# A decoder layer on eight cores: own-row slabs behind whole units, and row slabs in pairs

**Profile.** How to read it: one execution, slowest core, us unless ns; L and a number is a source line. 1 busy time by engine, 2 the same in 40 slices (tenths; PEclk the granted TensorE clock), 3 DMA queues, 4 the chain that set the end, 5 groups by cost and what they waited for, 6 DMA issues and landing times.

```text
span 486.8 us, 6661 instructions; the slowest of 8 cores (480.0 to 486.8 us)
## 1 busy us (share of the span) xinstructions
PE 465.0 (96%) x2233; PEld 272.0 (56%) x2233; DVE 187.1 (38%) x220; ACT 181.1 (37%) x229; POOL 55.9 (11%) x73
## 2 busy tenths in 40 slices
PE   6799999999999999999999999999999999999764
PEld 5687565555655556555556587536888853333110
DVE  2994647576855624154117121861221012011202
ACT  4971257557576545035034111653233110001100
POOL 1484023132330320000000000000000000000000
PEclk9999999999999999999999999999999999999999
DMA  7999998998998999999999997999999879999993
GB/s 212 308 287 334 314 290 289 326 303 249 303 323 280 292 304 290 321 341 345 311 330 345 347 302 243 342 313 349 333 322 329 303 211 315 283 338 344 341 323 135
DMA packets 41952, 148.15 MB, mean 304 GB/s; under 512 B 4672, under 2 KB 6080, under 8 KB 41920
## 3 DMA queue, kind: packets, MB, share of 16 engines
q1 hardware_dynamic: 41056, 146.94, 93.3%
q10 hardware_dynamic: 864, 0.79, 0.6%
HBM read 147.19 MB, written 0.52 MB: 303 GB/s over the span
## 4 chain that ended last, share of the span: by engine, by line
PE 84%; SPq 7%; DMA 5%; ACT 1%; DVE 1%; issue 1%; DVEq 0%; ACTq 0%
PE bank L843 30%; PE bank L833 13%; PE bank L835 12%; PE bank L834 12%; SPq L736 7%; DMA ring_stages<-w_slabs 4%; PE bank L855 3%; PE bank L868 3%; PE bank L856 3%; PE bank L857 3%; DMA stage<-w_slabs 2%; PE bank L883 1%; PE bank L965 1%; PE bank L967 1%; PE bank L966 1%
## 5 line engine op out<-in xcount | busy, mean ns | idle before, releaser
L833 PE MATMUL bank<-act,w_hl 128*128 128x512 f32 x256 | 103.1, 403 | 4.6 <-DVE w_hl L1188 1.8
L835 PE MATMUL bank<-act,w_hl 128*128 128x512 f32 x256 | 99.9, 390 | 0.0
L834 PE MATMUL bank<-act,w_hl 128*128 128x512 f32 x256 | 99.8, 390 | 0.0
L843 PE MATMUL bank<-stage,x_own 128*64 128x512 f32 x368 | 85.1, 598 | 0.0
L833 PEld LDWEIGHTS bank<-act,w_hl 128*128 128x128 f32 x256 | 48.0, 188 | 32.8 <-issue 23.6
L835 PEld LDWEIGHTS bank<-act,w_hl 128*128 128x128 f32 x256 | 48.1, 188 | 10.4
L834 PEld LDWEIGHTS bank<-act,w_hl 128*128 128x128 f32 x256 | 48.1, 188 | 9.4 <-issue 0.2
L843 PEld LDWEIGHTS bank<-stage,x_own 128*64 128x64 f32 x368 | 24.6, 136 | 47.8 <-issue 47.8
L1173 DVE TENSOR_TENSOR w_hl<-stage,w_hl 128x1024 fp32r<-128x1024 f32 x25 | 31.1, 1248 | 38.9 <-ACT w_hl L1021 38.9
L1021 ACT CAST w_hl<-stage 128x1024 fp32r<-128x1024 f32 x25 | 26.0, 1042 | 41.9 <-PE bank L835 22.9
L1161 ACT ACTIVATE px<-bank,stage 128x512 f32<-128x512 f32 x16 | 11.0, 687 | 41.9 <-PE bank L857 41.9
(11 more groups left out here) (245 smaller groups left out, 563.5 us busy)
## 6 DMA issues: line engine op xcount, KB each, us to landing
stage<-w_slabs SPq DMA_DIRECT2D x153, 512.0 KB, 10.4
lru_stages<-w_slabs SPq DMA_DIRECT2D x33, 512.0 KB, 15.2
late_stages<-w_slabs SPq DMA_DIRECT2D x21, 512.0 KB, 18.5
ring_stages<-w_slabs SPq DMA_DIRECT2D x11, 512.0 KB, 16.3
probs_stages<-w_slabs SPq DMA_DIRECT2D x8, 512.0 KB, 14.7
tok_stage<-w_slabs SPq DMA_DIRECT2D x7, 512.0 KB, 9.9
stage<-xT SPq DMA_DIRECT2D x6, 512.0 KB, 13.7
heads_stage<-w_slabs SPq DMA_DIRECT2D x5, 512.0 KB, 14.6
```

The lines of the kernel that those rows point to most:

```text
L833: pe.matmul(dst, hi, act[:, k, 0, :], start=k == 0, stop=False)
L834: pe.matmul(dst, hi, act[:, k, 1, :], start=False, stop=False)
L835: mm = pe.matmul(dst, lo, act[:, k, 0, :], start=False, stop=k == KC - 1)
L843: mm = pe.matmul(dst[a * OWN:(a + 1) * OWN, :], own, slab[:, a * SEQ:(a + 1) * SEQ], start=k == 0, stop=last)
```

**Starting point.**

| | before |
|---|---|
| time, median of 3 | 487.44 us |
| the profiled execution: its time | 488.37 us |
| its span (slowest core; all cores 480.0 to 486.8) | 486.8 us |
| TensorE busy | 465.0 us (96%) |
| VectorE, ScalarE busy | 187.1, 181.1 us |
| moved by DMA | 148.15 MB, mean 304 GB/s |
| granted clock of the cores | 0.991 to 0.999 |
| chain that ended last | PE 84%, SP's queue 7%, DMA 5% |
| own-row matmuls (L843), the largest group | 368, 85.1 us |

**Task.**

```python
h = rms_norm(x, norm_g)
q, k, v, g_attn, xr, g_lru, m_attn, m_lru = split(h @ w_in)    # 1024 wide, the last two 2048
q, k = rms_norm(q), rms_norm(k)                                # per head of 128, 8 heads
ya = moba_attention(q, k, v) * silu(g_attn)                    # blocks of 256 of 512: causal
xr = causal_depthwise_conv(xr, conv_w, conv_b)
yb = rg_lru(xr, ...) * silu(g_lru)                             # gates, then a linear scan over time
merged = sigmoid(m_attn) * (ya @ w_up_attn) + sigmoid(m_lru) * (yb @ w_up_lru)
x = x + merged @ w_out
x = x + (p @ w_ple) * sigmoid(rms_norm(x) @ w_ple_gate + b)
```

**Change tried.** The call that puts own-row slabs in the list is made behind every second half unit, with the same running total, so that ten slabs stand behind each whole unit. In the loop over the row slabs two row slabs are put down at a time, and the four value slabs that belong to these two stand behind them.

```diff
     for i, unit in enumerate(units):
         slabs.append(unit)
-        fill(FIRST_FILL + (early - FIRST_FILL) * (i + 1) // len(units))
+        if i % 2:
+            fill(FIRST_FILL + (early - FIRST_FILL) * (i + 1) // len(units))
     slabs += [("unit", last + u, s) for s in range(2) for u in range(JOINT)]
     fill(taken + FILL_SLABS)
-    for i in range(XT_SLABS + 1):
-        if i < XT_SLABS:
-            slabs.append(("rows", i, 0))
-        if i:
-            slabs += [("v", k, 0) for k in range(PAIR * (i - 1), PAIR * i)]
+    for i in range(0, XT_SLABS, 2):
+        slabs += [("rows", i, 0), ("rows", i + 1, 0)]
+        slabs += [("v", k, 0) for k in range(PAIR * i, PAIR * (i + 2))]
     fill(len(between))
```

**Effect.** About level: a run takes 0.46% less time than it did.

| | before | after |
|---|---|---|
| time, median of 20 runs each | 487.34 us | 485.14 us |
| ratio, 95% interval | | 0.9954 (0.9943 to 0.9965) |
| span of the profiled execution | 486.8 us | 483.5 us (cores 479.5 to 483.5) |
| TensorE busy | 465.0 us | 460.6 us |
| moved by DMA | 148.15 MB | 148.15 MB |

The kernel is 0.46% faster, 2.2 us by the medians. Two of the 20 executions after (544 and 545 us), and two of the six of each kernel in the last two experiments (505 to 506 us), show a lower granted clock on one die; these medians count them (without them it is 485.03 us here), the ratios do not. The page of the kernel after says where the time is spent: the span first, then the shares of the chain of work that ended last ("issue" is time in which an engine waited for nothing that the profile shows), then the transfers into the staging area.

What follows compares the result with a forecast made beforehand. TensorE was taken to bound the kernel where the change acts; 2.0 us (middle) plus 0.6 us (rows) made 2.6 us saved, of which 2.4 would arrive: 487.4 - 2.4 = 485.0 us, range 481.8 to 489.3 us.

Steps and rivals of the forecast that it cites:

- The number of round trips: TensorE, split to plain products and back: ten fewer in the middle ten units, three fewer among the rows.
- The price of a round trip: TensorE's switch to slabs and back: 0.09 + 0.11 = 0.20 us more than none; 2.0 us middle, 0.6 us rows.
- Nearly all of it to arrive: From TensorE's path before the tail to the kernel's end: of 2.6 us saved, 2.4 us arrive.
- The burst: Stretches of ten slabs: 5.2 MB used in 8.9 us against 2.7 MB landing; about five slabs must lie ready.
- A tail limited by transfers that still passes the gain on: Tail, from about 420 us: limited by transfers, but begins with slots TensorE has freed, so nearly all the saving arrives.
- The way to the other side: Slots run dry near each ten-slab stretch's end: 7 us new waits against 2.6 saved, 491.8 us; slower has 0.17.

Runs made afterwards that it cites:

- the last two experiments: The changed kernel measured again, 483.79 us, ratio 0.9938; and the changed kernel with its first row slab loaded seven places earlier, 483.19 us, ratio 0.9925.

**Why the prediction was right in its time, and wrong in two of its terms.**

The main cause of the gain is the one that was predicted: TensorE makes 13 fewer round trips between the split products and the own-row or value products, at 0.33 to 0.37 us each, and it is TensorE that sets the pace up to the end of the rows. With only the row slabs put in pairs, three changes fewer made the stretch of the rows 1.12 us shorter on TensorE and the kernel 1.0 us faster. The time came out at 485.14 us where 485.0 was forecast, but that closeness is luck: the sum was too small in what is saved and left out what is given back, and the two errors nearly cancelled.

- **The number of round trips** was right. TensorE goes back to split products 18 times in the middle (from the first own-row slab to the first row slab) where it did 28 times, and between the rows the stretches of values fell from seven to four.
- **The price of a round trip was mis-sized.** It was put at 0.20 us, from the step into the stretch (0.32 us against the usual 0.23) and from the step between the first two split products behind it (0.34). That leaves out two steps inside the stretch: before the change its first pair of records took 0.48 us to the next start (142.63 to 143.11) and its last pair 0.53 us to the first split product (146.54 to 147.07), where the others took 0.43. That is 0.15 us more, and it is what the stretches show: five slabs took 4.44 us, ten 8.73 us and not 8.88. With the row slabs in pairs alone, three round trips fewer made the stretch of the rows 1.12 us shorter, 0.37 us each, alike on all 8 cores; with 18 changes added in the middle each cost 0.33 to 0.35 us beyond its own matmul; and with the idle time taken out of the middle it is 280.6 us against 284.0, 0.35 us each. So TensorE saved 3.5 + 1.1 = 4.6 us, and not 2.6.
- **"Nearly all of it to arrive" failed as a step.** It was said that nearly all of the saving would reach the end. Of the 4.6 us only 1.7 us were left when TensorE had done the row and value slabs: 284.0 us of the middle became 283.5, not 280.6. The other 2.9 us went into a wait of TensorE before the last round of attention scores (2.3 us as a mean of the cores) and, on three cores, into slower matmuls behind it. In a second measurement of the same kernel the wait was 1.5 us; there TensorE was 3.3 us earlier at the end of the rows and the ratio 0.9938.
- **The burst did its harm elsewhere than forecast.** The danger was seen in ten slabs in a row running the slots dry. They did not: TensorE waited for no own-row slab in the middle. Instead a whole stretch of ten frees its slots in one go, so more transfers are queued at once; slabs of the staging area took 14.0 us from issue to landing where they took 10.4, and in the area of the first row slab 16.0 where they took 9.5. Seven or eight transfers were ahead of that slab where it had been two or three, and it landed 11.8 to 13.9 us after its issue where it had been 4.8 to 7.6. ScalarE, working in order, stood before that slab, and the last scores behind ScalarE. With only the ten slabs behind whole units there is the same wait (and no gain, ratio 0.9999), with only the row slabs in pairs there is none (0.9977), and with the row slab merely loaded seven places earlier the wait is gone on all cores. That the longer queue is what delays the slab fits these numbers: with four or five transfers ahead, as the 18 added matmuls left it, the slab landed after 6.0 to 9.9 us. But no run changed the queue's length and nothing else.
- **A tail limited by transfers that still passes the gain on** was right, and the runs support the reason given, that the tail begins with the slots that TensorE has freed. Before, at the end of the rows 120.9 MB had landed and the DMA share of that stretch was 0.925; of its 60 us the queue of transfers stood 27 us for slots that TensorE had still to free (core 1; after the change 15 us). After it is 120.7 MB, 1.7 us earlier, and the tail takes 85.2 us as against 85.3. Where the transfers had fallen behind (119.4 MB landed, by a split moved back that held a slot and the queue for 15.5 us) the tail took 3.0 us more and the lead of TensorE was lost. This is one run; among the others, with 120.5 to 121.0 MB, the tail varies from 84.8 to 86.1 us and does not follow the bytes.
- **The way to the other side**, the case that was made for a slower kernel (7 us of waits for slabs, 491.8 us), did not come about. The new waits were a third of that and of another kind.

What stays open is whether and why the two parts do more together than apart: 0.9999 and 0.9977 alone, 0.9954 and 0.9938 together, each uncertain by 0.001 to 0.002. At the end of the rows the leads of TensorE add up within what two measurements differ, 0.9 us and 1.3 us alone against 1.7 and 3.3 us together. What differs lies behind that point: with the ten slabs behind whole units alone the tail took 86.0 us, and what made it longer isn't settled.

**What to carry to other kernels.**

Price a change of kind by comparing a long stretch with short ones, and not by the gaps at its ends alone: here 0.33 to 0.37 us a round trip instead of 0.20. Coarser turns of a consumer lengthen the queue of its transfers; look for the one transfer that an in-order engine waits for and load it a few places earlier. When the tail is limited by transfers, compare the bytes that have landed at its start: here an earlier start was passed on where about as many had, and lost in the one run where 1.3 MB were missing.

**What the runs showed of the hardware.**

- Going in, the cost of a change follows the array's tile rather than the change from split to plain f32; coming back, the rows do not separate the two. From a split product (tile 128x128) to a plain f32 product of 128x64 it is 0.32 us to the next start before the change (142.31 to 142.63 us); to a plain f32 transposition, which has the 128x128 tile, it is 0.24 us, hardly more than the usual 0.23. But behind that transposition the first two split products start 0.31 us apart, nearly as far as behind own-row slabs (0.34). In the timeline of the kernel after:

```profile
305.69 0.39 PE L834 MATMUL bank<-act,w_hl 128*128 128x512 f32 x1
305.93 0.60 PE L882 MATMUL bank<-ident,probs 128*128 128x128 f32 x4
306.28 0.48 PE L832 MATMUL bank<-act,w_hl 128*128 128x512 f32 x1
306.59 0.40 PE L833 MATMUL bank<-act,w_hl 128*128 128x512 f32 x1
...
307.52 0.40 PE L834 MATMUL bank<-act,w_hl 128*128 128x512 f32 x1
307.85 0.65 PE L842 MATMUL bank<-lru_stages,x_own 128*64 128x512 f32 x2
```

  The Trainium skill, "TensorEngine Tiling (Array Packing)", Key Properties, says that a change of the tiling mode, not of the tile alone, drains TensorE. These rows agree with that on the way in; no run here changed the data type alone.
- A wait of 2 us on TensorE can cost more than itself. In the slowest core of the kernel after, the eight records of the scores behind the wait of 2.05 us took 3.03 us from their first start to the next product's (314.41 to 317.44 us), where the same ones took 1.83 us before (316.15 to 317.98 us). The granted clock was 0.74 on average from 312 to 318 us, so in part the lower level, 1.2 GHz. The scores before, the scores after, and that stretch after:

```profile
316.15 1.03 PE L986 MATMUL bank<-k_area,ones 128*64 128x512 f32 x4
317.01 1.03 PE L990 MATMUL bank<-k_area,q_own 128*64 128x512 f32 x4
317.98 1.08 PE L843 MATMUL bank<-lru_stages,p_raw 128*64 128x512 f32 x4
...
314.41 1.60 PE L985 MATMUL bank<-k_area,ones 128*64 128x512 f32 x4 [2.05 <-ACT k_area L1125]
315.74 1.98 PE L989 MATMUL bank<-k_area,q_own 128*64 128x512 f32 x4
317.44 2.32 PE L842 MATMUL bank<-stage,p_raw 128*64 128x512 f32 x8
...
312.00:318.00 6.00, 3.95 (x12) 1.42 (x12) 2.48 (x5) 5.94 (x9) 0.00 (x0) 0.74 1.00 326
```

  Three of the eight cores show such a loss of clock; the other five waited (1.2 to 2.5 us) without one.
- The time of a transfer from issue to landing grows with the transfers ahead of it. For the same 512 KB row slab, over 8 cores each: 4.8 to 7.6 us with two or three ahead (kernel before), 6.0 to 9.9 with four or five (18 matmuls added), 11.8 to 13.9 with seven or eight (kernel after), 18.6 to 20.1 with eleven or twelve (slab loaded seven places earlier). From seven ahead upwards that is near 1.6 us for each one ahead, the time that 512 KB take at the 330 GB/s of these stretches (an estimate from the rows: 0.524 MB / 330 GB/s); with two or three ahead it was 1 to 4 us more than this gives.
- TensorE's schedule repeats closely where nothing is waited for: the middle of 284 us was equal within 0.1 us on all 8 cores, and so were the rows (60.2 us) and, after, 59.1 us.
